# Attention that takes the output projection into its steps, in a two-layer decoder kernel

## The diff under test

- The projection moves into `attend`. While the feed-forward part runs, GpSimd splits w_o into its two float32r parts and stores them in DRAM; `attend` loads them in 128 pieces of 512 KB through a ring of three buffers, one piece for three products of 512 columns. The products of tile i - 1 are placed in the steps of tile i, behind a step's first transpose; those of the last tile stand in the last unit's steps and, eight pieces, at the end.
- The bank of the projection's sum is taken from the scores, which keep three banks: two for the selected branch, and one for the window and the compressed scores, where there were two. The window keys are kept in a ring of four tiles.
- The value product takes the values of two groups together: one product for a key tile, 128 columns of values held and 512 columns moving. Half of its result, the other group's, is not used. The copy from the bank takes 64 partitions x 512 instead of 128 x 256. The rows of w_o are reordered to the new layout of heads.
- GpSimd splits the attention's result (`out_parts`), VectorE adds the residual rows (`add_rows`, 16 of 128 x 512) in the steps.
- `project_out` becomes `route`: it loads the finished rows and has the norm and the routing only, with two transpose banks instead of one.

```diff
+            def split_out_weights(n):
+                c, k = divmod(n, KT)
+                if n:
+                    pool.wait_ge(s_wo_lo, n)
+                pool.dma_start(wo_raw[:, :], w_o[c * P:(c + 1) * P, k * W:(k + 1) * W]).then_inc(s_wo_loaded, 16)
+                pool.wait_ge(s_wo_loaded, 16 * (n + 1))
+                if n:
+                    pool.wait_ge(s_wo_out, 16 * n)
+                pool.tensor_copy(wo_split[:, 0, :], wo_raw[:, :]).then_inc(s_wo_hi, 1)
+                pool.wait_ge(s_wo_hi, n + 1)
+                pool.tensor_tensor(wo_split[:, 1, :], wo_raw[:, :], wo_split[:, 0, :], ALU.subtract).then_inc(s_wo_lo, 1)
+                pool.wait_ge(s_wo_lo, n + 1)
+                pool.dma_start(wo_parts[n * P:(n + 1) * P, :].rearrange("p (l n) -> p l n", l=2), wo_split[:, :, :].bitcast(F32)).then_inc(s_wo_out, 16)
+
+            for n in range(2 * KT):
+                split_out_weights(n)
+            pool.wait_ge(s_wo_out, 16 * 2 * KT)
...
-        vs, vw = first_sum[:, :].rearrange("p (i n) -> p i n", i=TILES), sb("vw", [P, TILES, N_KV * DH])
+        NEAR_TILES, PIECES, SLOTS, C = 4, 3, 8, 512
+        vs, vw = first_sum[:, :].rearrange("p (i n) -> p i n", i=TILES), sb("vw", [P, NEAR_TILES, N_KV * DH])
+        ot = [sb(f"ot{s}", [P, R, P]) for s in range(2)]
+        ot_hi, ot_lo = (sb(n, [P, SLOTS, P], F32R) for n in ("ot_hi", "ot_lo"))
+        wo = [sb(f"wo{s}", [P, 2, C], F32R) for s in range(PIECES)]
+        xt = [sb(f"x{s}", [P, C]) for s in range(2)]
...
-        s_ps = ctx.enter_context(nc.psum_tensor("att_s", [P, 4, 512], F32))
+        s_ps = ctx.enter_context(nc.psum_tensor("att_s", [P, 3, 512], F32))
         t_ps = [ctx.enter_context(nc.psum_tensor(f"att_t{s}", [P, R, P], F32)) for s in range(3)]
         o_ps = ctx.enter_context(nc.psum_tensor("att_o", [P, 512], F32))
+        out_ps = ctx.enter_context(nc.psum_tensor("att_out", [P, C], F32))
...
-        bank_of, read_before, last_use, turns = [], [], [-1] * 4, [0, 0]
+        bank_of, read_before, last_use, turns = [], [], [-1] * 3, 0
         for n, (kind, x, y) in enumerate(order):
             selected = kind == "unit" and y % 2 == 0
             if selected and x // 4 >= 4:
                 banks = (0, 1)
             else:
-                banks = (2 * (not selected) + turns[selected] % 2,)
-                turns[selected] += 1
+                banks = (turns % 2,) if selected else (2,)
+                turns += selected
...
+        FILL_LAST = (0, 0, 4, 8, 12, 16, 20, 22, 24)
+        FILL, FILL_SECOND = (0, 0, 2, 4, 6, 8, 10, 11, 12), (0, 0, 0, 0, 0, 0, 4, 8, 12)
...
+            def load_piece(n):
+                if n >= PIECES:
+                    sp.wait_ge(s_piece, n - PIECES + 1)
+                _, c, k = piece_at(n)
+                at = (c * KT + k) * P
+                sp.dma_start(wo[n % PIECES][:, :, :].bitcast(F32), wo_parts[at:at + P, :].rearrange("p (l n) -> p l n", l=2)
+                             ).then_inc(s_wo[n % PIECES], 16)
...
+            def out_parts(w):
+
+                at = R * w % SLOTS
+                to = slice(at, at + R)
+                pool.wait_ge(s_oevac, 2 * w + 2)
+                if w >= 2:
+                    j, half = divmod(w - 2, 2)
+                    pool.wait_ge(s_piece, 2 * KT * j + KT + R * half + R)
+                pool.tensor_copy(ot_hi[:, to, :], ot[w % 2][:, :, :]).then_inc(s_parts_hi, 1)
+                pool.wait_ge(s_parts_hi, w + 1)
+                pool.tensor_tensor(ot_lo[:, to, :], ot[w % 2][:, :, :], ot_hi[:, to, :], ALU.subtract).then_inc(s_parts, 1)
...
-                if u >= 2:
-                    act.wait_ge(s_ot_out[u % 2], 16 * (u // 2))
-                act.copy(ot[u % 2][:, :, :], o_ps[:, 0:2 * P].rearrange("p (a q) -> p a q", a=2)).then_inc(s_oevac, 1)
+                if u >= 4:
+                    act.wait_ge(s_parts, u // 2 - 1)
+                own = slice(u % 2 * DH, (u % 2 + 1) * DH)
+                act.copy(ot[u // 2 % 2][own, :, :], o_ps[own, :].rearrange("p (a q) -> p a q", a=R)).then_inc(s_oevac, 1)
...
+            def add_rows(h):
+                dve.wait_ge(s_piece, half_pieces(h))
+                dve.wait_ge(s_x[h % 2], 16 * (h // 2 + 1))
+                of = s_ps[:, 0, :] if h == 2 * LAST + 1 else out_ps[:, :]
+                dve.tensor_tensor(xt[h % 2][:, :], of, xt[h % 2][:, :], ALU.add).then_inc(s_x2, 1)
...
+                keys, ring = (kt_near, NEAR_TILES * P) if b % 2 else (kt, SEQ)
                 t0 = max(0, i - 2) * P if b % 2 else 0
-                for c0 in range(t0, (i + 1) * P, 512):
-                    c1 = min(c0 + 512, (i + 1) * P)
+                c0 = t0
+                while c0 < (i + 1) * P:
+                    c1 = min(c0 + 512, (i + 1) * P, c0 // ring * ring + ring)
                     for hl in range(2):
-                        last = pe.matmul(score_bank(n)[:, c0 - t0:c1 - t0], q, kt[:, 4 * (b % 2) + g, hl, c0:c1],
+                        last = pe.matmul(score_bank(n)[:, c0 - t0:c1 - t0], q, keys[:, g, hl, c0 % ring:c0 % ring + c1 - c0],
                                          start=(hl == 0), stop=(hl == 1))
+                    c0 = c1
...
-                v = vc[:, g, :] if branch == "cmp" else (vw if branch == "win" else vs)[:, t, g * DH:(g + 1) * DH]
-                for parity in range(2):
-                    last = pe.matmul(o_ps[parity * DH:(parity + 1) * DH, 0:2 * P].rearrange("p (a q) -> p a q", a=2), v,
-                                     pt[m % 4][0:rows, parity:R:2, :], start=start, stop=stop)
-                last.then_inc(s_pv, 1)
+                two = slice(g // 2 * P, g // 2 * P + P)
+                v = (vc[:, :, :].rearrange("p g d -> p (g d)")[:, two] if branch == "cmp"
+                     else vw[:, t % NEAR_TILES, two] if branch == "win" else vs[:, t, two])
+                pe.matmul(o_ps[:, :], v, pt[m % 4][0:rows, :, :], start=start, stop=stop).then_inc(s_pv, 1)
+
+            def out_product(n, factor):
+                j, c, k = piece_at(n)
+                own = s_ps[:, 0, :] if j == LAST and c else out_ps[:, :]
+                at = (KT * j + k) % SLOTS
+                if factor == 0:
+                    pe.wait_ge(s_wo[n % PIECES], 16 * (n // PIECES + 1))
+                    if c == 0 and k % R == 0:
+                        pe.wait_ge(s_parts, 2 * j + k // R + 1)
+                    if k == 0 and j == LAST and c:
+
+                        pe.wait_ge(s_sread, len(order))
+                    elif k == 0 and n:
+
+                        pe.wait_ge(s_x2, 2 * j + c)
+                rows, w = ((ot_hi, 0), (ot_hi, 1), (ot_lo, 0))[factor]
+                product = pe.matmul(own, rows[:, at, :], wo[n % PIECES][:, w, :], start=(k == 0 and factor == 0),
+                                    stop=(k == KT - 1 and factor == 2))
+                if factor == 2:
+                    product.then_inc(s_piece, 1)
+
+            def out_products(u, b):
+
+                if u < 4:
+                    return
+                first, steps = 12 * (u - 4), FILL_LAST if u == 4 * TILES else FILL_SECOND if u % 4 == 1 else FILL
+                for m in range(first + steps[b], first + steps[b + 1]):
+                    out_product(m // 3, m % 3)
 
             def values_part(u, b):
                 if b == 0 and u:
                     for m in range(ahead(u - 1), first_pt[u]):
                         values(m)
-                for m in part(u, b):
+                ms = part(u, b)
+                for m in ms:
                     transpose_p(m)
+                    if m == ms[0]:
+                        out_products(u + 1, b)
                     if (m - first_pt[u]) % 2 and m - first_pt[u] >= 3:
                         values(m - 3)
                         values(m - 2)
+                if not ms:
+                    out_products(u + 1, b)
...
+            for n in range(N_PIECES - 8, N_PIECES):
+                for factor in range(3):
+                    out_product(n, factor)
...
-        acc = [ctx.enter_context(nc.psum_tensor(f"out_acc{s}", [P, D], F32)) for s in range(2)]
-        t_ps = ctx.enter_context(nc.psum_tensor("out_t", [P, KT, P], F32))
+        t_ps = [ctx.enter_context(nc.psum_tensor(f"out_t{s}", [P, KT, P], F32)) for s in range(2)]
...
-            def multiply(i, c, ks):
-                s = i % 2
-                if ks[0] == 0:
-                    pe.wait_ge(s_otlo, i + 1)
-                    if i >= 2:
-
-                        pe.wait_ge(s_x2, 2 * (i - 2) + c + 1)
-                out = acc[s][:, c * C:(c + 1) * C]
-                for k in ks:
-                    if i == 0 and k % HK == 0:
-                        pe.wait_ge(s_wlo, c * 2 + k // HK + 1)
-                    pe.matmul(out, ot_hi[s][:, k, :], w_hi[:, c, k, :], start=(k == 0), stop=False)
-                    pe.matmul(out, ot_hi[s][:, k, :], w_lo[:, c, k, :], start=False, stop=False)
```

(168 more changed lines are left out.)

83 lines of the change are left out of this document (35 added, 48 removed).

## The program it belongs to

```python
def nsa_mixer(h, w_qg, g_q, w_o, rel_bias, k_cmp, v_cmp, k_slc, v_slc, k_win, v_win):
    ...
    def block(qb):
        ...
        s = jnp.einsum('bqgrd,bcgd->bgrqc', qblk, k_cmp, preferred_element_type=jnp.float32)
        ...
        o_cmp = jnp.einsum('bgrqc,bcgd->bqgrd', p_cmp.astype(v_cmp.dtype), v_cmp)
        ...
        o_slc = jnp.einsum('bgrqnl,bgqnld->bqgrd', p.astype(vs.dtype), vs)
        ...
        o_win = jnp.einsum('bgrqk,bkgd->bqgrd', p.astype(vw.dtype), vw)
        return gblk[..., 0:1] * o_cmp + gblk[..., 1:2] * o_slc + gblk[..., 2:3] * o_win
    out = lax.map(block, jnp.arange(S // Q_BLOCK))
    out = out.transpose(1, 0, 2, 3, 4, 5).reshape(B, S, HD)
    return out @ w_o
...
            x = x + nsa_mixer(h, w_qg[j], g_q[j], w_o[j], rel_bias, *shared)
        h = rmsnorm(x, norm_ffn[layer])
        ...
            x = x + moe(h, router[i], moe_wg[i], moe_wu[i], moe_wd[i])
```

## Baseline

| | us |
|---|---|
| median of 3 runs | 3940.76 (3938.45 to 3944.49) |
| the profiled execution | 3939.68, its span 3937.9 |
| attention, first score to last copy | 1216 to 1692 |
| projection and routing, to the last slot table | 1692 to 1838 |
| PE busy in the whole span | 3808.6 (97%) |
| DVE / ACT / POOL busy in the whole span | 2342.2 / 1655.7 / 457.4 |

### Its profile

The page is one execution under the profiler, slowest core; times in us unless marked ns, Lnnn a source line. Parts: engine busy times, 40 slices in busy tenths (PEclk is TensorE's granted clock), DMA queues, the critical chain, the costliest instruction groups (busy, mean ns, idle before and its releaser), DMA issues.

```text
span 3937.9 us, 61001 instructions
## 1 busy us (share of the span) xinstructions
PE 3808.6 (97%) x22398; PEld 3335.5 (85%) x22398; DVE 2342.2 (59%) x3784; ACT 1655.7 (42%) x2459; POOL 457.4 (12%) x490
## 2 busy tenths in 40 slices
PE   8999999999998899997999999999999999999998
PEld 7888888887877666676999999999999999999987
DVE  6877775554436877645555555566654545455567
ACT  4333333333434777832333322333343444444455
POOL 1000000001221444414000100100010101001010
PEclk9999999999998999998999999999999999999999
DMA  4443446652553110044333433443455555546577
GB/s 148 155 163 145 174 155 251 214 203 97 174 165 94 55 41 30 19 150 175 146 128 128 160 128 128 145 174 138 152 211 191 199 190 180 212 179 218 212 262 271
DMA packets 180689, 626.00 MB, mean 159 GB/s; under 512 B 28399, under 2 KB 56591, under 8 KB 143986
## 3 DMA queue, kind: packets, MB, share of 16 engines
q1 hardware_dynamic: 169266, 591.32, 41.8%
q0 software_dynamic: 9184, 30.32, 2.9%
q10 hardware_dynamic: 2064, 2.10, 0.2%
HBM read 532.39 MB, written 91.91 MB: 159 GB/s over the span
## 4 chain that ended last, share of the span: by engine, by line
PE 51%; DVE 1%; DMA 0%; issue 0%; ACT 0%; DVEq 0%; POOL 0%; POOLq 0%; SPq 0%; ACTq 0%
PE moe_ps L459 11%; PE moe_ps L461 11%; PE moe_ps L460 11%; PE moe_ps L510 5%; PE moe_ps L511 5%; PE moe_ps L512 5%; PE moe_ps L506 1%; PE moe_ps L437 1%; PE moe_ps L468 1%; PE moe_ps L469 1%; PE moe_ps L472 0%; DMA moe_wd_raw<-in_moe_wd 0%; PE moe_ps L507 0%; PE moe_ps L504 0%; DVE moe_ht_lo L323 0%
## 5 line engine op out<-in xcount | busy, mean ns | idle before, releaser
L459 PE MATMUL moe_ps<-moe_ht_hi,moe_gu_hi 128*128 128x256 f32 (+4 forms) x3136 | 937.3, 299 | 1.4 <-DVE moe_ht_lo L323 1.4
L461 PE MATMUL moe_ps<-moe_ht_hi,moe_gu_lo 128*128 128x256 f32 (+4 forms) x3136 | 937.1, 299 | 0.0
L460 PE MATMUL moe_ps<-moe_ht_lo,moe_gu_hi 128*128 128x256 f32 (+4 forms) x3136 | 936.5, 299 | 0.0
L244 ACT CAST moe_gu_hi<-moe_gu_raw 128x2048 fp32r<-128x2048 f32 x226 | 430.8, 1906 | 508.1 <-PE moe_ps L461 489.7
L327 DVE TENSOR_TENSOR moe_gu_lo<-moe_gu_raw,moe_gu_hi 128x2048 fp32r<-128x2048 f32 x226 | 517.5, 2290 | 204.7 <-ACT moe_gu_hi L244 204.7
L459 PEld LDWEIGHTS moe_ps<-moe_ht_hi,moe_gu_hi 128*128 128x128 f32 x3136 | 596.8, 190 | 5.4 <-issue 1.7
L460 PEld LDWEIGHTS moe_ps<-moe_ht_lo,moe_gu_hi 128*128 128x128 f32 x3136 | 597.6, 191 | 3.5
L461 PEld LDWEIGHTS moe_ps<-moe_ht_hi,moe_gu_lo 128*128 128x128 f32 x3136 | 596.5, 190 | 0.0
L344 DVE TENSOR_TENSOR moe_hid<-moe_act_gate,moe_ps 128x256 f32<-128x256 f32 (+5 forms) x224 | 96.0, 429 | 469.5 <-PE moe_ps L461 467.5
L510 PE MATMUL moe_ps<-moe_wd_hi,moe_hid_hi 128*128 128x512 f32 x896 | 353.1, 394 | 2.4 <-DVE moe_hid_lo L355 2.4
L511 PE MATMUL moe_ps<-moe_wd_lo,moe_hid_hi 128*128 128x512 f32 x896 | 350.6, 391 | 0.0
(11 more groups left out here) (398 smaller groups left out, 6704.9 us busy)
## 6 DMA issues: line engine op xcount, KB each, us to landing
moe_gu_raw<-in_moe_wgu SPq DMA_DIRECT2D x228, 1024.0 KB, 4.8
moe_wd_raw<-in_moe_wd SPq DMA_DIRECT2D x112, 1024.0 KB, 6.7
ffn_a_raw<-hid_parts SPq DMA_DIRECT2D x49, 512.0 KB, 3.8
first_sum<-in_ffn_wgu SPq DMA_DIRECT2D x14, 1024.0 KB, 6.6
shared<-in_ffn_wgu SPq DMA_DIRECT2D x14, 1024.0 KB, 4.8
h_rows<-in_ffn_wd SPq DMA_DIRECT2D x14, 1024.0 KB, 7.5
wd_parts<-h_rows SPq DMA_DIRECT2D x14, 1024.0 KB, 5.0
hid_parts<-h_rows SPq DMA_DIRECT2D x14, 1024.0 KB, 4.1
```

Source lines behind the costliest of these rows:

```text
L244: act.copy(gu_hi[s][:, :, :, :].rearrange("p a k c -> p (a k c)"), gu_raw[r][:, :]).then_inc(s_gu_hi, 1)
L459: pe.matmul(out[:, 0:W], gu_hi[s][:, half, k, :], ht_hi[:, k, 0:W], start=(k == 0), stop=False)
L460: pe.matmul(out[:, 0:W], gu_hi[s][:, half, k, :], ht_lo[:, k, 0:W], start=False, stop=False)
L461: last = pe.matmul(out[:, 0:W], gu_lo[s][:, half, k, :], ht_hi[:, k, 0:W], start=False, stop=(k == KT - 1))
```

## Timing with the edit

Run time went up by 2.9%.

The changed kernel takes 4056.93 us (median, 4046.7 to 4059.81) against 3942.62 for the kernel before on the same chip: ratio 1.0287, 95% interval 1.0266 to 1.0307, so 114 us slower, where 41 had been forecast. The profiled execution took 4058.24 us, its span 4056.4.

A forecast was written before the change was run, and what follows sets the result against it. TensorE's order of work was taken to bound the attention and the projection and routing stage. From 3941 us, 104 for the attention and 5 for the last loads were added and 68 for the stage subtracted: 3982 us, range 3945 to 4022.

The forecast's parts named there:

- the attention's old work fills some 345 of its 476 us: Attention: TensorE's old work, by starts, fills some 345 of 476 us; with 85 + 120 it needs 550.
- the two halves of the array run side by side, so a full-width value product costs more: Attention's value products: a key tile goes from 0.4 to 0.88 us, about 120 us more for 260 key tiles.
- the projection in the steps: Attention: the projection's 384 products, starting 0.23 us apart, move into it and add some 85 us of TensorE work.
- the end of the attention: After the last tile: the last eight pieces are within the attention's growth, and their loads may add 5 us.
- the routing stage: Old projection and routing stage, 146 us: without the products 78 us remain, VectorE busy about 50, giving back 68.
- GpSimd's split of w_o is free: Feed-forward part: GpSimd's splitting runs under it and costs nothing.

## Looking back

### Why the kernel is slower, and where the prediction failed

**The main cause.** TensorE had almost no free time in the attention, and the change gave it two kinds of work more: the value products at full width, and the projection. It was busy for 433 of 475 us before and for 604 of 628 after: 171 us of work came in, and only 17 of them found idle time. Both attentions had a granted clock of 0.97, so the clock is not the main reason; up to the fourth copy of a result it was 0.75 against 0.80, and over those 67 and 52 us that is an estimate of 6 us. Made twice, the old kernel's scores, 97 us by their columns, made the attention 80 us longer: work put on TensorE there reaches the end for the greater part. Behind the attention stand 17 us more, and the shorter routing stage gave back 55. With the value products put back to halves the kernel took 3989 us, 68 less than 4057; with only the widening, the kernel before took 54 more. The move of the projection, with its loads, its ring of pieces and the bank that it takes, is the other part, 47 us more than before.

Of the 73 us by which the forecast was too low (41 against 114), some 61 are in the attention with its end (170 against 109) and 12 in the routing.

**Wrong, and the step that failed: "the attention's old work fills some 345 of its 476 us".** The 345 were columns and starts within batches, which left 131 us free. TensorE's busy time, 433 of 475 us, left 42. The attention changes its kind of instruction some twenty times in a unit, and each group has time beside its columns: four score instructions of 1,792 columns in all took 1.01 us instead of 0.75, eight half-width ones 1.01 instead of 0.80. For the scores most of that is not the change of kind: made twice, eight instructions in one batch took 1.93 us, so four more took 0.92 beside 0.75 us of columns. How the missing 88 us (345 against 433) split over such things is not shown. In a unit of tile 6 of the kernel before, of 17.9 us, these two lines are the only ones with noteworthy idle time:

```profile
1607.52 1.19 PE L2487 MATMUL att_s<-kt,kvq_lo 128*128 128x512 f32 x4 [0.79 <-DVE att_neg_max L2419]
...
1611.38 0.65 PE L2529 MATMUL att_o<-att_pt,first_sum 128*64 128x256 f32 x4 [0.43 <-ACT att_pt L2246]
```

That is 1.2 us, under a tenth. The run with the scores made twice agrees: it added 108 us of busy time, and 28 of them were absorbed as idle time fell from 42 to 14. So the remark ahead of the prediction, that a busy share near 90% can hide free time, led the wrong way here: the idle time of the busy row was the right measure, and the sum of columns was not. With 345 us of old work and 205 of new the forecast needed 550 us, 579 at 95% busy. In truth 433 and 171 made 604, at 96% busy 628: the old work was 88 us more than taken, the new work 34 less.

**Right in kind, mis-sized: the two halves of the array run side by side, so a full-width value product costs more.** The prediction took from the starts that a key tile's products go from 0.40 to 0.88 us, 120 us for 260. They measured 0.51 and 0.86: 1.01 and 1.71 us for two key tiles in a running stream. The full-width side is right. The half-width side was read from one long batch and taken without what it costs to start and end a group: besides the 1.01 us, entering half width took 0.10 us more than entering full width, and the transposes behind it 0.06 more. With these the difference is 0.27 us a key tile, an estimate of 70 us, and the busy time went up by 70, 73 and 78 in three settings; 54, 60 and 58 us reach the end. The Trainium skill, TensorEngine Tiling (Array Packing), section Key Properties, says that such tiles run independently and that changing the tiling mode drains TensorE. The traces agree with both: half-width instructions of 256 columns start 0.10 us apart, a full-width one of the same columns 0.22, and the last projection product ahead of a half-width group took 0.33 us to the next start, ahead of a full-width group 0.23.

**Nearly right in size, but with no free time to go to: the projection in the steps.** It was taken at 85 us, its products at 0.23, and as fitting into free time for the greater part. With the value products in halves the attention was still 93 us longer than before (567.3 against 474.7): 98 us more busy time and 5 less idle. The granted clock of that attention was 0.95 against 0.97, by which an estimate of 12 to 14 of the 98 us is slower work. Cutting 368 of the 384 products to an eighth of their columns took only 23 to 25 us away, since a product has a smallest distance of 0.11 us however thin it is, 42 us for 384. The first behind a transpose took 0.31 us to the next start (1699.14 to 1699.45) where later ones take 0.23. One score bank is gone, too. The kernel before with its window and compressed scores in one bank had an attention 17 us longer and took 12 us more as a whole, nearly all in the first three tiles; but TensorE waited only about 1 us more in the first 62 us of that attention, and its granted clock there was 0.72 instead of 0.80, so that the bank itself costs 17 us is not shown. These parts were not each isolated in the changed kernel.

**Mis-sized: the end of the attention.** The prediction had the last eight pieces, 24 products or some 5.5 us at 0.23, in its sum, and at most 5 us more for their loads. 17 us it was. TensorE's timeline there:

```profile
1854.09 0.70 PE L2678 MATMUL att_out<-att_wo,att_ot_hi 128*128 128x512 f32 x2 [2.79 <-POOL att_ot_lo L2327]
...
1855.38 0.63 PE L2678 MATMUL att_s<-att_wo,att_ot_lo 128*128 128x512 f32 x1
1855.81 1.05 PE L2678 MATMUL att_out<-att_wo,att_ot_hi 128*128 128x512 f32 x2
...
1858.95 1.22 PE L2678 MATMUL att_s<-att_wo,att_ot_hi 128*128 128x512 f32 x2 [1.66 <-DMA att_wo<-wo_parts]
...
1866.89 0.73 PE L2678 MATMUL att_s<-att_wo,att_ot_hi 128*128 128x512 f32 x2 [1.23 <-DMA att_wo<-wo_parts]
1867.46 0.40 PE L2678 MATMUL att_s<-att_wo,att_ot_lo 128*128 128x512 f32 x1
```

TensorE waited 2.79 us for GpSimd's split of the last results and then 3.4 us in four waits for pieces, of which the ring holds three. The granted clock of the stretch was 0.70, so part of the products ran at the lower of the two levels, 1.2 GHz (1855.38 to 1855.81: starts 0.43 apart instead of 0.23).

**Nearly right: the routing stage.** Predicted was 78 us; it took 90. VectorE's busy time was forecast at 50 us and was 51. The waits were undersized. At the start of the stage TensorE waited 7.8 us for the first of the finished rows, which had been stored just before, and VectorE's first step on logits began at 1885.03, 16 us into the stage. Then VectorE waited 11.3 us in all for logits, 1.47 in most tiles, where it had waited 4.3 in the old stage: TensorE's short transposes and products of 8 columns ran at a granted clock of 0.50, against 0.88 in the old stage.

```profile
1875.65 1.97 PE L3003 MATMUL out_t<-ident,out_x 128*128 128x128 f32 x8 [7.80 <-DMA out_x<-out_x]
...
1901.78 0.17 DVE L2881 TENSOR_REDUCE out_top<-out_small 128x1 f32<-128x8 f32 x1 [1.47 <-PE out_small L3015]
...
1911.03 0.17 DVE L2881 TENSOR_REDUCE out_top<-out_small 128x1 f32<-128x8 f32 x1 [1.47 <-PE out_small L3015]
```

This tile takes 9.25 us (1901.78 to 1911.03). So the old stage, with 85 us of products in its 145, had hidden part of the routing behind them: taking the products out gave back 55.

**Right within 1.5 us: GpSimd's split of w_o is free.** The last products of the feed-forward part's second half started at 893.7 us against 892.2 before.

The Trainium skill, Trainium Kernel Development and Optimization, section Best Practices, says to judge the distance to roofline not by matmul busy time. The traces agree: PE's busy share went from 91% (433.23 of 475) to 96% (603.51 of 628) while half of the results of the value products is thrown away. As a measure of the free time, which is another question, the busy share served well here.

### To carry to other kernels

Before work is moved into "free" time of an engine, measure the free time: read the idle time of the engine's own row (42 us here, where the sum of columns gave 131), and double some work that is already there to see how much reaches the end, since a sum of columns leaves out what instructions take beyond their columns and what each change of kind costs. Two half-width products on the two halves of the array together take about as long as one of full width and as many columns each (2 x 0.10 against 0.22 us). Joining them into one product with twice the columns, half of whose result is thrown away, raised a key tile from 0.59 us, with its changes of kind, to 0.86. And a stage of short dependent steps that runs under long products loses its cover when the products are moved away, so its price after the move is its own chain, not the old stage less the products.

### What the runs showed of the hardware

- A plain float32 product to 64 result partitions (half of the array) and its partner on the other half overlap: 0.10 us from start to start for 256 columns, 0.22 us at full width. A group of eight cost 1.01 us, and 0.10 us to enter and 0.06 to leave beyond what a full-width group of plain float32 takes.
- Float32r products of 64 columns start 0.11 us apart, those of 512 columns 0.23: an eighth of the columns takes half of the time.
- With TensorE given only transposes and products of 8 columns between waits, the granted clock of a 90 us stretch was 0.50, the lower level, 1.2 GHz.
